# Four regions of h and one of the scores as places of the weight ring, the places by a table, and the last value unit, the output product and the turn to the MLP in another order

**Profiler page.** How to read it: one execution, slowest core, us unless ns; L and a number is a source line. 1 busy time by engine, 2 the same in 40 slices (tenths; PEclk the granted TensorE clock), 3 DMA queues, 4 the chain that set the end, 5 groups by cost and what they waited for, 6 DMA issues and landing times.

```text
span 1013.3 us, 9107 instructions; the slowest of 8 cores (1004.2 to 1013.3 us)
## 1 busy us (share of the span) xinstructions
PE 854.2 (84%) x3528; PEld 656.0 (65%) x3528; DVE 791.7 (78%) x653; ACT 501.2 (49%) x439; POOL 48.5 (5%) x28
## 2 busy tenths in 40 slices
PE   5588789999988999999999887788777676777677
PEld 3466667787766778878788676666555454455455
DVE  4798889876987778966894797888877777777777
ACT  5333346324324233342330764776766666666664
POOL 0223220000010000100000010000000000000000
PEclk9988988888999889899888986899999999999999
DMA  9999999898899998879996899999999999999991
GB/s 267 321 347 324 344 340 335 269 328 283 287 325 342 338 340 272 294 254 323 320 340 229 276 341 340 338 337 339 338 340 337 342 341 336 340 342 330 343 340 65
DMA packets 45084, 318.89 MB, mean 315 GB/s; under 512 B 4977, under 2 KB 5361, under 8 KB 6641
## 3 DMA queue, kind: packets, MB, share of 16 engines
q1 hardware_dynamic: 44608, 318.00, 93.6%
q10 hardware_dynamic: 434, 0.32, 0.2%
HBM read 317.78 MB, written 0.52 MB: 314 GB/s over the span
## 4 chain that ended last, share of the span: by engine, by line
issue 42%; PE 37%; DMA 10%; DVE 7%; ACT 3%; SPq 0%; DVEq 0%; POOLq 0%; POOL 0%; ACTq 0%
DMA early_ring<-stream 10%; PE bank L440 8%; PE bank L426 5%; PE bank L427 5%; PE bank L431 5%; PE bank L445 4%; PE bank L481 3%; DVE early_ring L1040 2%; DVE early_lo L1033 2%; PE bank L716 2%; PE bank L538 2%; ACT early_hi L802 1%; PE bank L668 1%; PE bank L523 1%; PE bank L501 1%
## 5 line engine op out<-in xcount | busy, mean ns | idle before, releaser
L1033 DVE TENSOR_TENSOR early_lo<-early_ring,early_hi 128x2048 fp32r<-128x2048 f32 x102 | 233.0, 2288 | 80.4 <-ACT early_hi L802 79.8
L802 ACT ACTIVATE early_hi<-early_ring 128x2048 fp32r<-128x2048 f32 x102 | 195.0, 1913 | 173.2 <-DMA early_ring<-stream 108.5
L1040 DVE CUSTOM_DVE_ANT_0 early_ring<-early_ring,silu_c,vec 128x2048 f32<-128x2048 f32 x96 | 224.3, 2345 | 16.8 <-DMA early_ring<-stream 16.8
L440 PE MATMUL bank<-early_hi,h 128*128 128x512 f32 x512 | 144.8, 430 | 30.2 <-DVE h L1051 25.9
L440 PEld LDWEIGHTS bank<-early_hi,h 128*128 128x128 f32 x512 | 104.2, 208 | 60.9 <-issue 20.9
L426 PE MATMUL bank<-h,early_hi 128*128 128x512 f32 x224 | 97.5, 435 | 3.7 <-ACT v_tok L816 3.7
L1033 DVE TENSOR_TENSOR early_lo<-early_ring,late_hi 128x2048 fp32r<-128x2048 f32 x36 | 81.9, 2289 | 16.5 <-ACT late_hi L802 16.5
L427 PE MATMUL bank<-h,early_hi 128*128 128x512 f32 x224 | 93.4, 417 | 0.0
L1033 DVE TENSOR_TENSOR late_lo<-late_ring,late_hi 128x2048 fp32r<-128x2048 f32 x35 | 79.4, 2288 | 12.8 <-ACT late_hi L802 12.7
L445 PE MATMUL bank<-early_lo,h 128*128 128x512 f32 x256 | 74.5, 416 | 3.1 <-DVE early_lo L1033 3.1
L802 ACT ACTIVATE late_hi<-early_ring 128x2048 fp32r<-128x2048 f32 x36 | 67.9, 1906 | 13.9 <-DMA early_ring<-stream 13.0
(11 more groups left out here) (174 smaller groups left out, 1151.4 us busy)
## 6 DMA issues: line engine op xcount, KB each, us to landing
early_ring<-stream SPq DMA_DIRECT2D x238, 1024.0 KB, 13.6
late_ring<-stream SPq DMA_DIRECT2D x46, 1024.0 KB, 29.3
silu_ring<-stream SPq DMA_DIRECT2D x12, 1024.0 KB, 29.5
x_sb<-x_t SPq DMA_DIRECT2D x4, 1024.0 KB, 12.1
rot_sb<-rot SPq DMA_DIRECT2D x2, 512.0 KB, 15.8
decay_sb<-decay SPq DMA_DIRECT2D x2, 512.0 KB, 12.5
x_own<-x_own_in SPq DMA_DIRECT2D x1, 512.0 KB, 11.3
out<-y_turned SPq DMA_DIRECT2D x2, 256.0 KB, 2.1
```

Source lines behind the costliest of these rows:

```text
L440: pe.matmul(banks[tb][:], h[:, k, part + tb * P128:part + (tb + 1) * P128], hi[:, at:at + GW], start=k == 0 and part == H_HI, stop=False)
L802: nc.scalar.activation(w_hi(w), ring(s), ACT.Copy).then_inc(hi_ready, 1)
L1033: nc.vector.tensor_tensor(w_lo(w), ring(s), w_hi(w).bitcast(F32), ALU.subtract).then_inc(lo_ready, 1)
L1040: nc.vector.tensor_tensor_reduce(slot, slot, silu_c[:], 1.0, vec[:, V_B + a:V_B + a + 1], ALU.mult, ALU.add, mod[:, a:a + 1]).then_inc(dot ...
```

**Starting point.**

- median of 3 runs: 1016.89 us (1015.13 to 1023.31)
- profiled execution: 1015.08 us
- span of the slowest core (2): 1013.3 us; all cores 1004.2 to 1013.3
- busy: PE 854.2 us (84%), DVE 791.7 (78%), ACT 501.2 (49%)
- stream: 318.89 MB, mean 315 GB/s

**Task.**

```python
mod = silu_c @ w_ada[l] + b_ada[l]                       # 96 chunks of the stream ("mod")
sh1, sc1, g1, sh2, sc2, g2 = jnp.split(mod, 6, axis=-1)
h = modulate(rms_norm(x, norm1_w[l]), sh1, sc1)
proj = h @ w_in[l]                                       # rq, rk, rv, rg, dq, dk, dv
...
y_ret = retention_chunkwise(rq_h, rk_h, rv_h, log_gamma)
y_ret = (y_ret - mu) * lax.rsqrt(var + GN_EPS)
y_ret = y_ret * ret_gn_w[l] * jax.nn.silu(rg)
y_dif = diff_attention(dq_h, dk_h, dv_h, lam)
y_dif = y_dif * lax.rsqrt(jnp.mean(y_dif * y_dif, -1, keepdims=True) + GN_EPS) * diff_subln_w[l] * (1.0 - lam_init)
mixed = jnp.concatenate([y_ret, y_dif], axis=-1) @ w_out[l]   # 16 chunks ("out")
x = x + g1[:, None, :] * mixed
h2 = modulate(rms_norm(x, norm2_w[l]), sh2, sc2)
mlp = jnp.square(jax.nn.relu(h2 @ w_mlp1[l])) @ w_mlp2[l]     # 64 + 64 chunks ("up", "down")
x = x + g2[:, None, :] * mlp
return rms_norm(x, final_norm_w)
```

**Modification.** The places come from a table instead of a simulated ring; a key phase takes one more modulation chunk per step and the last value unit one fewer. Place 11 (over prob and the differential queries) opens at the eighth `prob_turned`; places 12 to 15 lie over h, 12 and 13 opening when chunk 1 of unit rv1 is done, 14 and 15 when its chunk 3 is; each of them is used at most once, and 15 not at all. The two tiles of high parts for the output stage move, and two more are put where tables and strips stood. y of the differential heads is flipped after chunk 1 of rv1, y of the first retention heads right behind the unit. Three out chunks are split before the values of rv1 are taken. All four head outputs of the last group stand ahead of out chunk 0. The turn to h2 goes in quarters instead of halves, and four or five MLP chunks are split between its steps.

```diff
-PHASES = (..., ("rk1", "rg1", 3), ("rv1", None, 2))
+PHASES = (..., ("rk1", "rg1", 4), ("rv1", None, 1))
...
-LATE_PLACES = (("rv1", 3), ("out", 1), ("out", 1), ("out", 8), ("out", 8))
+H_PLACES = tuple(range(LATE_RING, LATE_RING + 4))
+H_OPENED = dict(zip(H_PLACES, (("rv1", 1), ("rv1", 1), ("rv1", 3), ("rv1", 3))))
+PLACE_OPENS_AT = {SILU_PLACE: ("dot_done", 96), KEY_PLACE: ("o_done", 4), VALUE_PLACE: ("o_done", 4), Y_PLACE: ("y_flipped", 3),
+                  DIF_PLACE: ("prob_turned", 8), **H_OPENED}
+PLACE_OF_CHUNK = (
+    "0123456013456123451023416023156021456013456123045162045362014632"
+    "506341260354621034625134602134561230416253146021b3452016435b1062"
+    "5b314052b3615024b3150624b351cd60472e89b351a6047289b351a6047289b3"
+    "51a6047289b351a6047289b351a6047289b351a6047289b351a6047289b351a6"
+    "047289b351a6047289b351a6047289b351a60472"
+)
...
 # SyncE, load(s)
-                elif SLOT[s] > SILU_PLACE:
+                elif SLOT[s] == DIF_PLACE:
+                    sp.wait_ge(prob_turned, NDIF)
+                elif SLOT[s] in (KEY_PLACE, VALUE_PLACE):
                     sp.wait_ge(o_done, 4)
-                    if SLOT[s] > SILU_PLACE + 2:
-                        sp.wait_ge(y_flipped, 3)
+                elif SLOT[s] == Y_PLACE:
+                    sp.wait_ge(y_flipped, 3)
+                elif SLOT[s] in H_PLACES:
+                    sp.wait_ge(chunk_done, done_of(*H_OPENED[SLOT[s]]))
...
-                if STREAM[s] == ("out", 8):
+                if STREAM[s] == ("out", X_OWN_AT):      # X_OWN_AT = 12
                     sp.wait_ge(chunk_done, UNIT_END["rv1"])
                     sp.dma_start(x_own[:], x_own_in).then_inc(x_own_landed, 16)
...
 # TensorE, unit rv1
-                for kk in range(1, 4):
-                    if j == 3 and kk == 3:
-                        pe.wait_ge(y_scaled, 2)
-                        flip_y(0, (gate_ready, 2))
-                        ret_scores(GH)
-                        ret_scores(GH + 1)
-                    kv_kt("rv1", j, kk, None)
+                kv_kt("rv1", j, 1, None)
+                if j == 1:
+                    pe.wait_ge(y_scaled, 2)
+                    flip_y(0, (gate_ready, 2))
+                if j == 2:
+                    ret_scores(GH)
+                    ret_scores(GH + 1)
+                kv_kt("rv1", j, 2, None)
+                kv_kt("rv1", j, 3, None)
+            pe.wait_ge(y_gated, 1)
+            flip_y(1, (y_weighted, 1))
+            ret_scores(GH + 2)
+            ret_scores(GH + 3)
...
-            for r in range(2):
+            for r in range(GH):
                 head_out(NDIF + GH + r)
-            for r in range(2, GH):
-                ret_scores(GH + r)
...
 # ScalarE
-            take_values("rv1")
             round_y(0)
-            for n in range(1, KT):
+            round_w("rv1", 3)
+            for n in range(len(WHOLE), OUT_EARLY):      # OUT_EARLY = 3
                 round_w("out", n)
+            take_values("rv1", range(2))                # the other two on VectorE
+            for n in range(OUT_EARLY, KT):
+                round_w("out", n)
...
 # VectorE, the turn to the MLP
+            rest_w("up", (0, 0))
+            residual(0, 0)
+            rest_w("up", (0, 1))
+            residual(0, 1)
+            rest_w("up", (0, 2))
             residual(0, 2)
             weigh_x1(0, 0)
             residual(0, 3)
             for b in range(1, NB):
                 weigh_x1(0, b)
-            rest_w("up", (0, 0))
             mean_eps(0)
...
             norm_x1(0)
+            shift_h2(0)
             norm_x1(1)
-            shift_h2(0)
             shift_h2(1)
             rest_h2(0)
```

More of the change, by code:

```diff
@@ L111 @@
 WEIGHTS = [c for c in STREAM if c[0] != "mod"]
-W_AT = {c: w for w, c in enumerate(WEIGHTS)}
+WHOLE = ()
+SPLIT = [c for c in WEIGHTS if c not in WHOLE]
+W_AT = {c: w for w, c in enumerate(SPLIT)}
 S_AT = {c: s for s, c in enumerate(STREAM)}
@@ L128 @@
 DONE = {c: n + 1 for n, c in enumerate(finish_order())}
-LATE_PLACES = (("rv1", 3), ("out", 1), ("out", 1), ("out", 8), ("out", 8))
+SILU_PLACE = RING
+KEY_PLACE, VALUE_PLACE, Y_PLACE, DIF_PLACE = (SILU_PLACE + 1 + n for n in range(4))
+H_PLACES = tuple(range(LATE_RING, LATE_RING + 4))
+H_OPENED = dict(zip(H_PLACES, (("rv1", 1), ("rv1", 1), ("rv1", 3), ("rv1", 3))))
+PLACES = LATE_RING + len(H_PLACES)
+RETIRED = {place: ("out", 12) for place in H_PLACES}
+PLACE_OPENS_AT = {SILU_PLACE: ("dot_done", 96), KEY_PLACE: ("o_done", 4), VALUE_PLACE: ("o_done", 4), Y_PLACE: ("y_flipped", 3),
[7 more added lines that the diff above has]
+)
 def ring_places():
-    took = {"first": 3.6, "dq0": 1.0, "out": 0.8, "up": 0.8, "down": 0.8}
-    free, before, used = [0.0] * RING, [None] * LATE_RING, [0] * LATE_RING
+    before, used = [None] * PLACES, [0] * PLACES
     at, stood, last = [], [], []
-    landed = tensor = vector = 0.0
-    for s, (stage, i) in enumerate(STREAM):
-        place = free.index(min(free))
+    for s, digit in enumerate(PLACE_OF_CHUNK):
+        place = int(digit, 16)
         at.append(place)
@@ L146, in ring_places @@
         last.append(before[place])
[L147 to L153, removed]
         before[place], used[place] = s, used[place] + 1
-        free += [tensor] * LATE_PLACES.count((stage, i))
+    assert len(at) == len(STREAM)
     return at, stood, last
+KEPT_HI = NHI, NHI + 1
+TABLE_HI, SCRATCH_HI = NHI + 2, NHI + 3
+LATE_HI_FREED = ("rv1", 2), ("rv1", 2), ("rv1", 3), ("out", 1)
+NEVER = len(WEIGHTS) + 1
 def hi_places():
     free, at, freed = [0] * NHI, [], []
-    for c in WEIGHTS:
+    for c in SPLIT:
         if c == ("dq0", 0):
@@ L166, in hi_places @@
         if c == ("dv1", 0):
-            free[NHI] = len(WEIGHTS) + 1
-        if c == ("out", 0):
-            free += [DONE["rv1", 3]] * (LATE_NHI - NHI)
+            free[NHI] = NEVER
+        if c == ("out", len(WHOLE)):
+            free[NHI:] = [DONE[chunk] for chunk in LATE_HI_FREED]
         slot = free.index(min(free))
@@ L296, in block_kernel, with place @@
+        last_ring = sb("last_ring", [P128, 2, CHUNK], F32, over_h)
+        over_h.close()
+        over_h = ExitStack()
+        sb("y_region_again", [P128, KT, 3 * OWN], F32, over_h)
+        h_ring_lo = sb("h_ring_lo", [P128, 2, CHUNK], F32R, over_h)
+        sb("kept_region", [P128, 2 * CHUNK + (KT + 8) * OWN], F32, over_h)
+        last_ring_lo = sb("last_ring_lo", [P128, 2, CHUNK], F32R, over_h)
+        over_h.close()
         sb("h_region", [P128, KT, H_COLS])
-        def place(slot, early, late, last):
-            return early[:, slot] if slot < RING else last[:] if slot == SILU_PLACE else late[:, slot - SILU_PLACE - 1]
+        def place(slot, early, silu, late, freed, last):
+            if slot < LATE_RING:
+                return early[:, slot] if slot < RING else silu[:] if slot == SILU_PLACE else late[:, slot - KEY_PLACE]
+            return freed[:, slot - LATE_RING] if slot < LATE_RING + 2 else last[:, slot - LATE_RING - 2]
@@ L301, in ring @@
         def ring(s):
[L302 removed]
+            return place(SLOT[s], early_ring, silu_ring, late_ring, h_ring, last_ring)
         def w_lo(w):
[L305 removed]
+            return place(SLOT[S_AT[SPLIT[w]]], early_lo, silu_lo, late_lo, h_ring_lo, last_ring_lo)
         def w_hi(w):
             slot = HI_SLOT[w]
[L309 removed]
+            if slot < NHI:
+                return early_hi[:, slot]
@@ L311, in block_kernel @@
+            if w < W_AT["out", len(WHOLE)]:
+                return third_hi[:]
+            if slot in KEPT_HI:
+                return kept_hi[:, slot - NHI]
+            return table_hi[:] if slot == TABLE_HI else scratch_hi[:]
         bank = [ctx.enter_context(nc.psum_tensor(f"bank{i}", [P128, TOK], F32)) for i in range(8)]
@@ L313, in block_kernel, with head_sq, strip @@
         MIX = [bank[4], bank[5], bank[7], bank[0]]
+        def head_sq(group):
+            return (prob, mask, mask, q_ret.rearrange("p a b -> p (a b)"))[group][0:OWN, 0:GW]
+        def strip(n):
+            at = n % 2 * TB * OWN
+            return strips[:, n % 2] if n < NDIF + GH + 2 else mask[:, at:at + TB * OWN]
         def ret_bank(r):
             return OWN_BANK if r >= GH and r % 2 == 1 else SCORES
-        landed = [sem(f"landed{i}") for i in range(LATE_RING)]
+        landed = [sem(f"landed{i}") for i in range(PLACES)]
         c_landed, vec_landed, const_landed, lam_landed = sem("c_landed"), sem("vec_landed"), sem("const_landed"), sem("lam_landed")
@@ L700, in end_mix @@
                     .then_inc(own_spread, 1)
-            for r in range(2):
+            for r in range(GH):
                 head_out(NDIF + GH + r)
-            for r in range(2, GH):
-                ret_scores(GH + r)
             for n, k in enumerate(OUT_TILES):
+                pe.wait_ge(y_ready, next(i for i, part in enumerate(Y_PARTS) if k in part) + 1)
+                if ("out", n) in WHOLE:
+                    s = S_AT["out", n]
```

(122 more changed lines are left out.)

89 lines of the change are left out of this document (47 added, 42 removed).

**Effect.** New time over old: 0.9865, so faster.

| | before | changed |
|---|---|---|
| median | 1016.01 us (4 runs) | 1003.95 us (4 runs, 1001.86 to 1005.58) |
| ratio, 95% interval | | 0.9865 [0.9838, 0.9891] |
| profiled execution, span of the slowest core | 1015.08, 1013.3 us | 1004.93, 1003.1 us |
| mean span of the 8 cores | 1008.2 us | 999.1 us |

The medians are 12.1 us apart, the ratio says 13.7, the mean spans 9.1.

What follows compares the result with a forecast made beforehand. The DMA stream sets the end, so only DMA time wasted ahead of 600 us counts: 10.0 us idle, about 2 of dips, perhaps 1 back, given as 11 off 1016.9, 1005.5 us; 999 to 1013 with 8 chances in 10.

Steps and rivals of the forecast that it cites:

- 10 us of idle near 550 us, plus 2 of dips, come back.: At 540 to 560 us, 10.0 us of DMA idle is regained, plus about 2 us from the dips beside it.
- The units before stay bound by PE and give nothing.: Units ahead of the last value unit: PE busy 69.2 of 70 us, so no gain expected there.
- Perhaps 1 us back at the turn.: At the turn to the MLP, perhaps 1 us of the gain is lost again.
- The turn to the MLP starts sooner: After the output stage: three out chunks already split put DVE 7 us ahead, so the turn starts sooner; no gain priced.
- Four chunks, 12.3 us.: Places opened around the last value unit: 4 chunks, 12.3 us of transfer that no longer wait.
- Output chunk 0 starts no later.: Ahead of out chunk 0: PE does two more head outputs (1.9 us) and a flip, filling the wait for values.
- The strongest way to the other side: Places full by 556 us, ring full again at the turn to the MLP, 12 us idled away: 1018 us.

**Why the prediction was right, and which steps of it were wrong.**

It said 1005.5 us, 11 us less than before. The changed kernel took 1003.95, 12.1 less by the medians. The bound was named rightly: from 800 to 975 us both kernels hold a DMA share of 1.00 (340 and 338 GB/s), so the end is set by how much of the stream is left and when. The Trainium skill, HBM Reference, Specifications (TRN2), gives about 358 GB/s per core when both cores of a pair stream; the trace's 338 to 340 is near that and under it.

**The main cause.** The changed kernel is faster because its stream is further on when the turn to the MLP is over: by 640 us it had moved 3.2 MB more (203.3 against 200.1), which is 9.4 us at 340 GB/s, and the mean span of its cores is 9.1 us shorter. On another chip it was 3.3 MB, 9.7 us, and 8.3 us. The table has each trace in three stretches, mean of the 8 cores: until the last matmul of the last value unit, from there to the first matmul of the MLP, and from there to the end; and what the DMA engines had moved when the MLP started and by 640 us. The first comparison ran on one chip, the experiments on a second and a third.

| kernel | value unit ends | to the MLP | MB moved by then | from there to the end | MB by 640 us | mean span |
|---|---|---|---|---|---|---|
| before, first chip | 555.4 | 63.6 | 193.0 | 389.2 | 200.1 | 1008.2 |
| changed, first chip | 554.3 | 59.0 | 195.5 | 385.8 | 203.3 | 999.1 |
| before, third chip | 538.6 | 63.5 | 192.9 | 385.6 | 206.1 | 987.8 |
| changed, third chip | 538.5 | 57.5 | 195.5 | 383.5 | 209.4 | 979.5 |
| new orders alone, third chip | 537.7 | 64.8 | 191.8 | 390.6 | 204.6 | 993.1 |
| with the places over h too, third chip | 537.6 | 63.2 | 191.6 | 391.9 | 204.7 | 992.7 |
| new places and moved modulation chunks, old orders, second chip | 544.3 | 63.6 | 196.2 | 384.8 | 205.2 | 992.7 |
| changed without the places over h, second chip | 541.4 | 57.1 | 192.2 | 390.6 | 206.6 | 989.1 |
| changed without any new place, second chip | 554.6 | 60.3 | 191.6 | 392.8 | 200.3 | 1007.7 |
| changed with the old turn, second chip | 545.5 | 60.0 | 196.4 | 385.3 | 206.0 | 990.8 |

In all ten traces the mean span is 1594 to 1597 us less the time that the bytes moved by 640 us take at 340 GB/s. Two things make the lead. The first is a ring that is nearly full when the MLP starts (2.5 MB more). A ring of 12 places can hold no more: 168 chunks ahead of the first MLP chunk and 12 places are 180 x 1.0486 = 188.7 MB, and the transfers that are no chunks are 318.9 - 296 x 1.0486 = 8.5 MB, so the ceiling is about 197 MB. The two runs with all new places and an old turn reach 196.2 and 196.4, and their streams stand around the start of the MLP, at 0 GB/s in single slices of 1.25 us. The second is that the first MLP chunk is used sooner after the value unit, 4.6 us on one chip and 6.0 on another, which lifts the ceiling sooner. A full ring is worth less than its bytes, as the stream of the changed kernel stands for a while behind the MLP's start too (301 GB/s from 620 to 630 us and 322 from 630 to 640 in the mean, 344 and 339 in the kernel before): 2.5 MB are 7.4 us, and the last stretch is only 3.4 us shorter on the first chip.

Neither half does it alone. With the new places and the moved modulation chunks under the old orders the stretch to the MLP stays at 63.6 us and the time at a ratio of 1.000 [0.997, 1.003]. With the new orders under the old stream and places it is 64.8 us, and the kernel took 998.0 and 1001.4 us beside 996.2. With the orders and only the places over h the kernel took 999.1 us, 1.004 [1.002, 1.006] of before, where all parts together were at 0.990 on that chip. What separates those last two is the place over the scores with its table and the four modulation chunks moved ahead. The moved chunks relieve VectorE: without the move output chunk 0 starts 10.9 and 11.3 us behind the value unit on the third chip, with it 6.5. And the moved chunks need the place over the scores: with all else of the change except the places over h the kernel took 996.2 us, and with that place taken away too, and the rule of before for the table, 1016.6. The place over the scores was not timed without the move, nor apart from its table.

Point by point:

- **"10 us of idle near 550 us, plus 2 of dips, come back."** This is the term that was mis-sized. From 520 to 580 us the lead grew by 1.3 MB, 3.8 us at 340 GB/s, and not by 12 us: 540 to 560 us moves 290 GB/s instead of 203 in the mean, but 520 to 540 us moves 283 instead of 330. On the third chip, where the kernel before moved 286 GB/s from 540 to 560 us and had little idle to give back, the gain was there all the same (mean span 8.3 us shorter).
- **"The units before stay bound by PE and give nothing."** Right for TensorE (the value unit ends at 554.3 instead of 555.4 us) and wrong for the stream: by 520 us the lead is 3.8 MB, 11.2 us, 2.6 MB of it by 450 us, before any place over h opens. The place over the scores with its table makes it: taken away from the new orders and stream on one chip, 165.4 MB instead of 169.8 are moved by 520 us.
- **"Perhaps 1 us back at the turn."** Mis-sized. The mean lead fell from 5.1 to 3.2 MB between 580 and 640 us, 1.9 MB or 5.6 us: the ring was full.
- **"The turn to the MLP starts sooner"** was named and left without a price. The way from the value unit's end to the first MLP matmul is 4.6 to 6.0 us shorter. From the last output matmul to the first of the MLP it is 7.9 instead of 11.1 us (8.5 instead of 11.0 on the third chip), and with the old turn put back alone it was 11.0 again. The output stage ahead of it gives 2.6 to 3.3 us, although TensorE stands 6.4 us in it for the last part of y; ahead of output chunk 0 1.1 us are lost on the first chip. With only the turn put back the ratio was 0.995 [0.993, 0.998], against 0.9865 and 0.990 for the whole change.
- **"Four chunks, 12.3 us."** The places were counted as equal. Without the three over h the ratio is 0.995 [0.992, 0.999], so they seem worth half of the gain or more (other chips, and intervals that touch the whole change's on the third); the ring then comes to the MLP 3 to 4 MB emptier (192.2 MB), and the stretch behind it takes 390.6 us.
- **"Output chunk 0 starts no later."** Right: 561.7 against 561.6 us in the mean, 562.59 against 563.41 on the slowest cores; the 2.2 us of waiting for the values are now filled.
- **The strongest way to the other side**, a ring full a second time at the turn, does happen. Under all the old orders nothing of the places' lead was left in the time (ratio 1.000); under the new ones the turn took 1.9 of 5.1 MB.

So the time came out by luck: 11.2 us of lead ahead of 520 us, priced at nothing, made up for 8 us too much near 550 us and nearly 5 us too little for the loss at the turn. 11.2 + 3.8 - 5.6 is 9.4 us, beside 9.1 of the mean spans.

**What to carry to other kernels.**

When the end of a kernel is bound by a stream, compare the bytes moved by a moment from which both kernels stream at the same full rate; that lead, divided by the rate, is the time gained (here 3.2 MB by 640 us, 9.4 us, for 9.1). An idle stretch of the DMA engines that goes away earlier counts only as far as its bytes are still ahead there. Extra buffers help until they are full at the last turn; beyond that, only reaching it sooner does, so price a reordered stage between two streamed ones by its own length. Count a buffer that opens early for all the units it serves, and when work that frees buffers is put later in an engine's order, look at what the load queue waits for.

**What was not expected.**

- The same parts were worth nothing alone: 1.004 of before with the new orders and the places over h, 1.000 with all the places and the moved modulation chunks under the old orders, 0.990 with everything (the second of these on another chip).
- Four modulation chunks earlier in the stream, with 7 places, cost more than the whole change gains: under the new orders and old places 1.021 [1.013, 1.029] with the move, and 998 and 1001 beside 996 us without it. One 1 MB transfer that could be issued only after a dot took 10.96 us; TensorE stood 6.55 and 3.63 us around it. With the place over the scores and its table the same stream took 996.2 us, some 20 us less.
- Between chips the kernel before took 1016.0, 1000.5 and 996.2 us. Its granted clock was 0.916 (one die) and 0.929 (the other) in the profile of the first and 0.962 to 0.972 on all cores of the last; its value unit ended at 555.4 and 538.6 us, and these 16.8 us are most of the difference, since the stretch to the MLP was the same (63.6 and 63.5). That the clock is the cause was not shown.
